# Preparing weights and half a convolution elsewhere: the own-token stage of a hybrid RWKV-7 and convolution layer, rewritten

**Profiler page.** One profiled execution on the slowest core, in us unless ns is written; L12 is line 12 of the kernel. 1 busy time (PEld: TensorE's weight loads), 2 busy tenths in 40 slices (PEclk: granted clock), 3 DMA queues, 4 the chain that ended last, 5 costly groups with the idle time before them and its releaser, 6 DMA issues.

```text
span 1411.8 us, 68980 instructions; the slowest of 8 cores (1396.9 to 1411.8 us)
## 1 busy us (share of the span) xinstructions
PE 1231.7 (87%) x30970; PEld 1093.0 (77%) x30970; DVE 871.5 (62%) x1977; ACT 736.3 (52%) x1708; POOL 634.4 (45%) x916
## 2 busy tenths in 40 slices
PE   4587864389999999999999999999999999997898
PEld 4577853378888888888888888888888888986563
DVE  2599984535656656576666656676656656664543
ACT  3232324457565566666565666666565666544421
POOL 1255641365455453635455453636455454431211
PEclk9798877689999999999999999999999999997899
DMA  7411141511010110101010101101010111006001
GB/s 163 91 60 60 61 142 45 146 61 63 4 63 4 63 33 35 38 29 63 5 63 4 63 34 34 40 26 64 4 64 4 64 34 57 10 6 222 3 17 45
DMA packets 46741, 73.81 MB, mean 52 GB/s; under 512 B 28880, under 2 KB 29776, under 8 KB 44400
## 3 DMA queue, kind: packets, MB, share of 16 engines
q1 hardware_dynamic: 46448, 69.40, 15.7%
HBM read 64.15 MB, written 5.24 MB: 49 GB/s over the span
## 4 chain that ended last, share of the span: by engine, by line
PE 60%; DVE 8%; ACT 8%; issue 4%; SPq 1%; DMA 1%; POOL 1%; ACTq 0%; DVEq 0%; POOLq 0%
PE b_acc L1662 26%; PE b_bank L1766 5%; PE b_bank L1750 5%; PE b_bank L1781 5%; DVE b_X_V L1526 3%; PE b_bank L1828 2%; PE b_acc L1693 2%; ACT b_xT L937 2%; PE b_acc L1681 2%; PE b_bank L1852 2%; PE b_bank L1794 1%; PE b_bank L1866 1%; PE b_bank L1963 1%; PE b_bank L1885 1%; ACT b_k_mod L1027 1%
## 5 line engine op out<-in xcount | busy, mean ns | idle before, releaser
L1662 PE MATMUL b_acc<-b_x_hi,b_w_hi 128*128 128x256 f32 x1152 | 339.7, 295 | 42.6 <-POOL b_x_lo L1192 33.1
L1662 PE MATMUL b_acc<-b_x_lo,b_w_hi 128*128 128x256 f32 x1152 | 339.7, 295 | 0.0
L1662 PE MATMUL b_acc<-b_x_hi,b_w_lo 128*128 128x256 f32 x1152 | 339.3, 295 | 0.0
L1662 PEld LDWEIGHTS b_acc<-b_x_hi,b_w_hi 128*128 128x128 f32 x1152 | 221.2, 192 | 47.7 <-POOL b_x_lo L1192 33.3
L1662 PEld LDWEIGHTS b_acc<-b_x_lo,b_w_hi 128*128 128x128 f32 x1152 | 221.2, 192 | 5.3 <-issue 0.8
L1662 PEld LDWEIGHTS b_acc<-b_x_hi,b_w_lo 128*128 128x128 f32 x1152 | 221.2, 192 | 4.6
L944 ACT ACTIVATE b_keep<-b_raw,b_mu 128x256 f32<-128x256 f32 x144 | 73.2, 508 | 282.7 <-DVE b_raw L1338 281.6
L1178 POOL COPY b_carry<-b_raw 128x1 f32<-128x1 f32 x144 | 34.7, 241 | 291.4 <-ACT b_raw L945 289.5
L595 PE MATMUL a_pj<-a_x_hi,a_w_hi 128*128 128x272 f32 x320 | 102.8, 321 | 48.0 <-DVE a_raw L549 28.1
L1338 DVE TENSOR_TENSOR b_raw<-b_acc,b_rs 128x256 f32<-128x256 f32 x144 | 60.0, 418 | 123.4 <-PE b_acc L1662 115.9
L1246 POOL TENSOR_TENSOR b_k_mod<-b_k_mod,b_mix 128x512 f32<-128x512 f32 x32 | 40.8, 1274 | 172.7 <-DVE b_log_W L1503 169.5
(11 more groups left out here) (219 smaller groups left out, 2980.4 us busy)
## 6 DMA issues: line engine op xcount, KB each, us to landing
b_xT<-in_xT_seen SPq DMA_DIRECT2D x16, 1024.0 KB, 4.8
b_xT<-in_x_seen SPq DMA_DIRECT2D x16, 1024.0 KB, 5.1
a_w<-in_w_units SPq DMA_DIRECT2D x20, 512.0 KB, 3.7
b_ow<-in_w_out SPq DMA_DIRECT2D x4, 1024.0 KB, 12.6
b_mix<-in_w_prefix SPq DMA_DIRECT2D x5, 576.0 KB, 10.7
a_xT<-in_xT_own SPq DMA_DIRECT2D x4, 544.0 KB, 9.9
a_x<-in_x_own SPq DMA_DIRECT2D x1, 2048.0 KB, 15.2
own_mix<-a_mix SPq DMA_DIRECT2D x8, 256.0 KB, 2.4
```

The source lines that it names most:

```text
L1662: last = pe.matmul(pj[g % 2], w[:, kb, cs], x[:, m % 2, kb], start=kb == 0 and n == 0, stop=kb == KB - 1 and n == 2)
```

**Starting point.**

| what | before |
|---|---|
| median of 3 runs | 1427.47 us (1427.19 to 1437.17) |
| the profiled execution's own time | 1413.62 us |
| its span on the slowest core | 1411.8 us |
| TensorE busy | 1231.7 us (87%) |
| VectorE busy | 871.5 us (62%) |
| ScalarE busy | 736.3 us (52%) |
| GpSimd busy | 634.4 us (45%) |

**Task.**

```python
h = rmsnorm(x, pre_g)                        # x: (1, 4096, 1024)
p = h @ w_in                                 # 2176 shifted columns, then 3 x 512 of the convolution
ps = p[..., :2176] + (prev_token(p) - p) * mu_shift
r, k, v, z_r, wd, ad = split(ps)             # 4 x 512, 64, 64
...                                          # decay, rate a, kk from wd, ad, k
o = wkv7_scan(r, decay, k, v, kk, a)         # state carried over all tokens, 8 heads x 64
y_rwkv = (group_norm_heads(o) + bonus) * silu(z_r)

u, gt, z_c = p[..., 2176:]                   # 3 x 512
c = causal_depthwise_conv(u * sigmoid(gt), dw_w, dw_b)   # 31 taps a channel
c = layer_norm(c, ln_g, ln_b)                # over the 512 channels
y_conv = silu(c) * silu(z_c)

x = x + rmsnorm(concat(y_rwkv, y_conv) @ w_out, post_g)
```

**Change tried.**

- The root mean square of the own tokens is taken ahead of the projection, by squares on ScalarE and matmuls with ones, and the tokens are scaled before their split in parts; the gates, `z` and the shift then read the accumulators directly, with no scaled copy in between. The first two units do their products with the high part of the tokens first.
- Small constants come packed in three loads (`fixed_consts`, `own_consts`, `state_consts`), where they were some twenty strided ones.
- `w_prefix` is loaded and split during the own stage, and the state stage's first block of tokens is loaded there too.
- Two of the convolution's four blocks are summed in the own stage as before. The taps of the other two, all 31 on VectorE, and the norm, gate and store of all four lie in the state stage: three steps behind every unit in the slots that prepare, three a slot afterwards, and what follows the taps in slots 12 to 24.
- A `z` unit has 24 matmuls of 512 columns, a shifted unit 48 of 258.
- The low part of the state stage's first block of tokens is one VectorE operation, where it was eight of GpSimd.

```diff
...
-OWN_CONSTS = ["ident", "mean", "ones"]
+OWN_CONSTS = ["ones"]
...
+        self.xt = placed("xT", [P, KB, RB])
+        self.mix = placed("mix", [P, 2, NU, RB])
+        self.whi = placed("w_hi", [P, KB, NU * P], F32R)
+        self.wlo = placed("w_lo", [P, KB, NU * P], F32R)
+        self.conv = placed("conv", [P, NP, OWN])
+        self.sz = placed("conv_silu_z", [P, NP, OWN])
+        self.odd = placed("conv_odd", [P, OWN])
+        self.G = placed("conv_glu", [P, NP - OWN_TAP_BLOCKS, OT])
         self.rooms = [self.mix[:].rearrange("p m u t -> p (m u t)")[:, k * NU * P:(k + 1) * NU * P] for k in range(2 * RB // P)]
-        self.g_loaded = ctx.enter_context(nc.semaphore("b_g_loaded"))
+        self.x0 = self.mix[:].rearrange("p m u t -> p (m u t)")[:, 0:2 * D].rearrange("p (j d) -> p j d", j=2)
...
+OWN_TAP_BLOCKS = 2
+FIXED = KB + 3 * NP + (NP - OWN_TAP_BLOCKS) * TAPS
+TAPS_A_UNIT = 5
...
+        def columns(u):
+            if U_U <= u < U_ZC:
+                return [(h * HB, (h + 1) * HB) for h in range(2)]
+            if u >= U_ZC:
+                return [(HALO, OT)]
+            return [(HALO - 2, HALO + OWN // 2), (HALO + OWN // 2 - 2, OT)]
...
+        def prefix_after(o, first_o):
+            kb = (o - first_o) // 2
+            return [kb] if o >= first_o and (o - first_o) % 2 == 0 and kb < KB else []
...
-                    weights(0)
-            load_shapes(sp, s_loaded)
-            sp.dma_start(xn[:, 0:4], inp["x_own"][HALO:].rearrange("(j p) d -> p j d", p=P)).then_inc(n_loaded, 16)
-            sp.dma_start(xn[0:HALO, 4], inp["x_own"][0:HALO]).then_inc(n_loaded, 16)
+                    sp.dma_start(first.fixed[:], inp["fixed_consts"]).then_inc(f_loaded, 16)
+            weights(0)
             weights(1)
-            with nc.allow_non_contiguous_dma("small constants"):
-                for b in range(NP):
-                    sp.dma_start(wcv[:, b, :], inp["dw_w"][0, :, b * P:(b + 1) * P].rearrange("t p -> p t")).then_inc(c_loaded, 16)
-                for k, name in enumerate(("dw_b", "ln_g", "ln_b")):
-                    sp.dma_start(cols[:, k, :], inp[name].rearrange("a (b p) -> p (a b)", p=P)).then_inc(c_loaded, 16)
-                sp.dma_start(mu[:], inp["mu_shift"].rearrange("a (b p) -> p (a b)", p=P)).then_inc(c_loaded, 16)
-            for o in range(2, len(OWN_ORDER)):
...
+                for kb in prefix_after(o, 2):
+                    prefix(kb)
+                if o == 6:
+                    sp.dma_start(first.xt[:], inp["xT_seen"][0]).then_inc(first.x_loaded, 16)
+                if o >= 4 and OWN_ORDER[o - 4] < SHIFT_UNITS:
+                    store(o - 4)
+            for o in range(units - 4, units - 1):
+                store(o)
+            sp.wait_ge(plo_ready, KB)
+            sp.dma_start(first.x0, inp["x_seen"][0:RB, :].rearrange("(j p) d -> p j d", p=P)).then_inc(first.n_loaded, 16)
+            store(units - 1)
...
+            def split_prefix(kb):
+                r = kb % len(first.rooms)
+                act.wait_ge(p_loaded[r], 16 * (kb // len(first.rooms) + 1))
+                act.activation(first.whi[:, kb], first.rooms[r], ACT.Copy, scale=first.gcol[:, kb:kb + 1]).then_inc(phi_ready, 1)
             for kb in range(KB):
                 act.wait_ge(x_loaded[kb * X_PARTS // KB], 16)
-                act.activation(xhi[:, kb], xt[:, kb], ACT.Copy, scale=gcol[:, kb:kb + 1]).then_inc(hi_ready, 1)
-                if kb == 0:
+                if kb >= 2:
+                    act.wait_ge(sq_used, kb - 1)
+                act.activation(x2[:, kb % 2], xt[:, kb], ACT.Square).then_inc(sq_ready, 1)
+            act.wait_ge(setup, 1)
+            act.wait_ge(sq_used, KB)
+            act.activation(rsb[:].rearrange("p (h t) -> p h t", h=2), pss[:, :, 0:HB], ACT.Sqrt, scale=1.0 / D, bias=eps[:]).then_inc(std_ready, 1)
+            for kb in range(KB):
+                act.wait_ge(xs_ready, kb + 1)
+                act.activation(xhi[:, kb], xt[:, kb], ACT.Copy).then_inc(hi_ready, 1)
+                if kb == 1:
                     split(0)
-            split(1)
-            act.wait_ge(n_loaded, 32)
-            act.wait_ge(setup, 1)
-            for j in range(5):
-                rows = slice(0, P if j < 4 else HALO)
-                act.activation(xn[rows, j], xn[rows, j], ACT.Square, accum_out=ss[rows, 0, j:j + 1]).then_inc(ss_ready, 1)
+                if kb == 5:
+                    split(1)
...
-                    act.activation(th[:, k % 2], raw[:, b], ACT.Tanh, scale=0.5).then_inc(gate_ready, 1)
+                    act.activation(th[:, k % 2], pj[:, b, :, 0:HB], ACT.Tanh, scale=0.5).then_inc(gate_ready, 1)
...
-                    act.activation(keep[:, n % 2], raw[:, b, HALO:], ACT.Copy, scale=mq[:, u:u + 1])
-                    act.activation(past[:, n % 2], raw[:, b, HALO - 1:OT - 1], ACT.Copy, scale=mu[:, u:u + 1]).then_inc(keep_ready, 1)
-                if o + 3 < len(OWN_ORDER):
+                    act.activation(keep[:, n % 2], pj[:, b, :, 2:2 + OWN // 2], ACT.Copy, scale=mq[:, u:u + 1]).then_inc(keep_ready, 1)
...
+                for kb in prefix_after(o, 4):
+                    split_prefix(kb)
...
+            v.wait_ge(std_ready, 1)
+            ch.link(v.reciprocal(rsb[:], rsb[:]))
+            v.wait_ge(f_loaded, 16)
             for kb in range(KB):
+                v.scalar_tensor_tensor(xt[:, kb], xt[:, kb], first.gcol[:, kb:kb + 1], rsb[:], MUL, MUL).then_inc(xs_ready, 1)
+            for kb in range(KB):
+                v.wait_ge(xs_ready, kb + 1)
                 v.wait_ge(hi_ready, kb + 1)
-                v.scalar_tensor_tensor(xlo[:, kb], xt[:, kb], gcol[:, kb:kb + 1], xhi[:, kb].bitcast(F32), MUL,
-                                       SUB).then_inc(lo_ready, 1)
-            v.wait_ge(s_loaded, 16 * len(OWN_CONSTS))
-            v.wait_ge(c_loaded, 16 * n_consts)
-            ch.link(v.tensor_scalar(wcv[:], wcv[:], 0.5, None, MUL))
-            v.tensor_scalar(mq[:], mu[:], -1.0, 1.0, MUL, ADD).then_inc(setup, 1)
-            v.wait_ge(ss_ready, 5)
-            ch.link(v.tensor_scalar(ss[:, 0], ss[:, 0], 1.0 / D, RMS_EPS, MUL, ADD))
-            rsqrt_small(v, ch, ss[:, 0], ss[:, 1], ss[:, 2])
-            for j in range(5):
-                v.tensor_scalar(diag[:, j], cst("ident"), ss[:, 1, j:j + 1], None, MUL).then_inc(rs_ready, 1)
-            v.wait_ge(rsb_ready, 2)
+                v.tensor_tensor(xlo[:, kb], xt[:, kb], xhi[:, kb].bitcast(F32), SUB).then_inc(lo_ready, 1)
+            v.wait_ge(c_loaded, 16)
+            v.tensor_scalar(wcv, wcv, 0.5, None, MUL)
+            v.tensor_scalar(first.taps, first.taps, 0.5, None, MUL)
+            ch.link(v.tensor_scalar(mq[:], mu, -1.0, 1.0, MUL, ADD))
+            v.sem_inc(setup, 1)
+            def low_prefix(kb):
+                v.wait_ge(phi_ready, kb + 1)
+                v.wait_ge(lo_ready, KB)
+                v.scalar_tensor_tensor(first.wlo[:, kb], first.rooms[kb % len(first.rooms)], first.gcol[:, kb:kb + 1],
+                                       first.whi[:, kb].bitcast(F32), MUL, SUB).then_inc(plo_ready, 1)
...
-                v.tensor_tensor(raw[:, b, 0:HB], pj[b][0][:], rsb[:, 0:HB], MUL)
-                v.tensor_tensor(raw[:, b, HB:], pj[b][1][:], rsb[:, HB:], MUL).then_inc(raw_ready, 1)
                 if U_U <= u < U_U + NP:
                     k = u - U_U
-                    v.wait_ge(raw_ready, o + 1)
+                    v.wait_ge(pj_filled, o + 1)
                     v.wait_ge(gate_ready, k + 1)
-                    v.scalar_tensor_tensor(G[:, k], th[:, k % 2], 1.0, raw[:, b], ADD, MUL).then_inc(glu_ready, 1)
+                    v.scalar_tensor_tensor(glu_halves(k), th[:, k % 2], 1.0, pj[:, b, :, 0:HB], ADD, MUL).then_inc(glu_ready, 1)
                 if u >= U_ZC:
                     k = u - U_ZC
                     v.wait_ge(tz_ready, k + 1)
-                    v.scalar_tensor_tensor(sz[:, k], sz[:, k], 1.0, raw[:, b, HALO:], ADD, MUL).then_inc(sz_ready, 1)
+                    v.scalar_tensor_tensor(sz[:, k], sz[:, k], 1.0, pj[:, b, 0], ADD, MUL).then_inc(sz_ready, 1)
+                if u < SHIFT_UNITS:
+                    n = shifted_at[u]
+                    v.wait_ge(keep_ready, n + 1)
+                    if n >= 2:
+                        v.wait_ge(mix_stored[n % 2], 16 * (n // 2))
+                    v.scalar_tensor_tensor(mix[:, n % 2], pj[:, b, :, 1:1 + OWN // 2], mu[:, u:u + 1], keep[:, n % 2], MUL,
+                                           ADD).then_inc(mixed, 1)
...
+                for kb in prefix_after(o, 5):
+                    low_prefix(kb)
+            for _ in pieces:
+                pass
...
+            def products(o, terms, first_term, last_term):
+                st, b = o % W_STAGES, o % 2
+                for h, (lo, hi) in enumerate(columns(OWN_ORDER[o])):
+                    for kb in range(KB):
+                        for n in terms:
+                            if o == 0:
```

(175 more changed lines are left out.)

291 lines of the change are left out of this document (132 added, 159 removed).

**Estimate beforehand.** The prediction took VectorE, not TensorE, to bound the own stage. It summed 1427 - 72 (own stage) - 23 (state stage's start) + 12 (delays from moved work) = 1344 us, with a range of 1316 to 1378.

**Effect.** Faster: a run takes 4.5% less time than it did.

The changed kernel takes 1369.39 us (median of 4 runs, 1357.77 to 1373.51) against 1430.76 us before (4 runs). The ratio is 0.9553 with a 95% interval of 0.9477 to 0.9629, so it is faster by 3.7 to 5.2%, about 61 us. The profiled executions lie closer together than the medians: their spans on the slowest core are 1411.8 us before and 1363.6 us after.

The account below looks back on a forecast made before the run.

Parts of the forecast that it names:

- The own stage is bound by VectorE: Own stage, kernel before: VectorE, not TensorE, sets the limit, busy 140.5 of 144 us from 56 to 200 us, TensorE 113.
- 72 us less: Own stage: with taps, norm and late start taken off, it ends near 175 us instead of 247.
- a ninth unit that ends near 115 us: Own stage: 54 taps, gates and three weight splits on VectorE, about 78 us from 40 us on, precede this end.
- the rest at 6 us a unit: Own stage, after the ninth unit: remaining units run at 6 us each, so the stage ends near 175 us.
- The first matmul of the projection: Own stage's beginning: the scaling chain put ahead moves the first matmul to near 25 us instead of 13.
- about 30 us, 23 less: State stage's start: with weights already split, the time until TensorE is steadily busy falls from 53 us to about 30.
- 12 us come back: State stage: moved taps and norm mostly fit VectorE's room, but its in-order work delays the chain by 12 us.
- The other side named in the prediction: All 70 us of moved work show, own stage stays near 215 us: about 1440 us; slower by over 1%, chance 0.02.
- the 60 to 70 us that it counted as moved: State stage: about 60 steps of taps and 20 of norm come back on VectorE, some 60 to 70 us.

**Why the prediction was right in direction and its gain too large.**

Forecast were 1344 us, in a range of 1316 to 1378 us; measured were 1369.39 us. The gain was put at 83 us and is 61 us. Below, "the start" is the issue of the state stage's first shape constant, and "slot n" begins with the scan of the decay in it; both are medians over the eight cores of one profile. In these profiles the cores' stretches add up to some 50 us less than before.

- **The main cause of the gain: the own stage ends 65 us earlier** (the state stage starts at 184.4 us, not 249.8). Taken in one order, it divides so: with only the constants of the kernel before packed, the start moved by 13 us, to 236.5; with the convolution's norm left out besides, by 23 us, to 213.7; the changed kernel with all taps kept in the own stage (tokens scaled ahead, accumulators read directly, weights of the state stage split here, the norm moved on and not left out) starts at 207.3, 6 us earlier; and with half of the taps moved away too it is 184.4, another 23 us. At the start the norm and the taps weigh the same. In the kernel's time the ratio to before fell by 1.9% without the norm (0.9898 to 0.9712) and by 1.7% with half the taps moved (0.9723 to 0.9553); each of these differences is uncertain by 0.6 to 1%, and they don't rank the two.
- **"The own stage is bound by VectorE" was right for two thirds of it.** It is bound so up to 120 us in the changed kernel. After that, from 120 to 160 us, TensorE is busy 40.00 of 40 us and VectorE 9.11.
- **The own stage: 72 us less were forecast, 65 came.** The forecast end, near 175 us, was the sum of a ninth unit that ends near 115 us and of the rest at 6 us a unit. The rest is 11 units, and by its own figures this gives 181 us. The first matmul of the projection was forecast near 25 us and came at 30.4 us. In the profile of the changed kernel's slowest core the ninth unit ends at 91.3 us, the tenth begins at 100.2, behind the wait for a gated unit, and TensorE then works without a gap to 172.3 us, 6.6 us a unit; the state stage's first instruction comes at 185.4 us. So the tail began 15 us earlier than forecast, and was 12 us longer than the 60 us that were counted; the 13 us of the change of stages, for which the sum had no term, came on top. That the sum came near is in part luck. Some of it is the clock: the eight shifted units took 6.42 us each on six cores at a granted clock of 0.81, and 5.84 us on the two cores at 1.00.
- **The step that failed: the start of the state stage was to take "about 30 us, 23 less".** TensorE is steadily busy there only from about 242 us on, 56 us behind the first instruction (53 us were read off before). From the start to slot 2 it took 125.0 us before and 129.2 us after, 4 us more and not 23 less. The early split did help: the first scaled unit comes 17.5 us after the first shape constant instead of 27.3 us, and with no taps in the slots that only prepare the stretch is 8 us shorter than before (117.1 us). But it is no longer the weights that are last then. VectorE waits for the stage's constants until 196.7 us, and TensorE after that 8.3 us for the squares of the first tile's keys and 4.4 us for the inverse root of the next block of tokens. And the early taps, which the prediction counted under the slots, take 12 us of it.
- **"12 us come back" was near in total, and wrongly placed.** The taps in slots 2 to 12 are free: 318.5 us for 318.6. The price is in the slots that only prepare, 12 us, and with the norm in slots 12 to 24, at most some 5 us. The first comes from VectorE's program order: where taps stand between the steps of an inverse root, TensorE waits for its end. What the norm's steps hold up was not traced.
- Slots 24 to 30 took 204.8 us for 199.8 before. With no convolution in the state stage at all they took 207.4 us, and with the weight loads of the own stage reordered and the same state stage 201.6 us, so this difference is not told apart from scatter.
- The other side named in the prediction, 1440 us with every microsecond of the moved work showing, did not come near: of the 60 to 70 us that it counted as moved 12 to 17 show.

Why one tap costs 1.26 us on average in the own stage and 0.74 us at its best is seen in the timelines of VectorE and of GpSimd in the changed kernel (start us, duration, operation):

```profile
49.12 2.88 DVE L536 SCALAR_TENSOR_TENSOR b_conv<-a_glu,a_consts,b_conv 128x512 f32<-128x512 f32 x1
51.92 0.74 DVE L536 SCALAR_TENSOR_TENSOR b_conv_odd<-a_glu,a_consts,b_conv_odd 128x512 f32<-128x512 f32 x1
52.58 0.74 DVE L536 SCALAR_TENSOR_TENSOR b_conv<-a_glu,a_consts,b_conv 128x512 f32<-128x512 f32 x1
53.24 0.74 DVE L536 SCALAR_TENSOR_TENSOR b_conv_odd<-a_glu,a_consts,b_conv_odd 128x512 f32<-128x512 f32 x1
53.91 2.88 DVE L536 SCALAR_TENSOR_TENSOR b_conv<-a_glu,a_consts,b_conv 128x512 f32<-128x512 f32 x1
```

```profile
46.27 5.18 POOL L477 TENSOR_TENSOR a_w_lo<-a_w,a_w_hi 128x1024 fp32r<-128x1024 f32 x2 [8.26 <-ACT a_w_hi L401]
53.34 2.90 POOL L477 TENSOR_TENSOR a_w_lo<-a_w,a_w_hi 128x1024 fp32r<-128x1024 f32 x1 [1.90 <-ACT a_w_hi L401]
```

A tap takes 2.88 us when it falls beside a low part of the weights on GpSimd (until 51.45 us, and again from 53.34) and 0.74 us in the gap between. The Trainium skill, "SBUF — State Buffer", section "SBUF: two separate sides", says that VectorE operations with two inputs in SBUF and GpSimd operations that read SBUF share a port pair that one holds for a whole instruction while the other blocks; these rows agree. The moved taps became somewhat cheaper: the 58 in the state stage take 0.92 us on average and at most 1.77, the 46 in the own stage 1.26 and at most 2.89. GpSimd isn't less busy beside them (227.79 of the 426 us from 204 to 630 us, and 44.90 of the 80 from 40 to 120), but its operations are shorter there: its low parts of tokens take 0.81 us on average, where its low parts of weights take 2.65. That this is the reason was not tested.

**What to carry to other kernels.**

Moved work is free only where the engine that takes it isn't in the chain of the moment: three taps a slot cost nothing in full slots, and 27 taps cost 12 us in all in the slots that fill the pipeline. The early ones also stand closer together, three behind every unit, and no run separates this from their place. Read the limit stretch by stretch: a stage bound by one engine for its first two thirds gains from that engine's relief only until the other engine becomes the limit (46 taps taken off it, 58 us of work, gave 23 us). Before taking away what seems to hold an idle stretch, look for a second cause that ends at the same time: with the weight loads issued in another order the kernel took 1365.48 us, a ratio of 0.9545 for 0.9553, for the gated unit was as late. And give the change from one stage to the next a term of its own in the sum: here TensorE did nothing for 17.3 us across it.

**What the runs showed of the hardware.**

- Four strided loads of 15.5 KB each held the issuing queue for 23.04 us; one packed load of the same constants was issued in 0.61 us.
- After a short idle stretch of TensorE its granted clock can be half of what it was before. Windows of the changed kernel, between 1144 and 1158 us:

```profile
1144.00:1147.00 3.00, 3.00 (x134) 2.68 (x127) 1.39 (x4) 2.45 (x9) 1.82 (x4) 1.00 0.73 192
1147.00:1151.00 4.00, 0.86 (x22) 0.72 (x16) 3.61 (x10) 0.64 (x3) 0.69 (x2) 0.89 0.33 124
1151.00:1155.00 4.00, 4.00 (x24) 3.88 (x21) 0.74 (x2) 3.50 (x9) 0.00 (x0) 0.50 0.02 4
1155.00:1158.00 3.00, 3.00 (x31) 2.80 (x31) 0.00 (x0) 2.19 (x5) 0.00 (x0) 0.68 0.00 0
```

TensorE was idle for 3.14 us, and ran at 0.50 of its clock, its lower level of 1.2 GHz, from 1151 to 1155 us. The Trainium skill, "TensorE: Matmul & The Clock Gate", Part 1, gives two levels, 1.2 and 2.4 GHz; the 0.50 and 1.00 here agree.

- The same own stage had different granted clocks in one profile. Windows from 120 to 160 us of the changed kernel on cores 0 and 5:

```profile
120.00:160.00 40.00, 40.00 (x331) 40.00 (x332) 12.04 (x11) 12.41 (x14) 16.20 (x6) 1.00 0.42 136
120.00:160.00 40.00, 40.00 (x298) 39.76 (x297) 9.11 (x11) 13.61 (x16) 17.03 (x6) 0.81 0.38 129
```

With TensorE busy 40.00 of 40 us on both, core 0 ran 331 matmuls at a granted clock of 1.00 and core 5 298 at 0.81, and they started the state stage at 181.1 and 185.7 us. In the profile of the changed kernel without early taps the slowest core was granted 1.00 here, too. A gain of 5 us in one profile proves nothing until the clocks have been compared.
